# Modulating the opening of a two-block transformer kernel one channel tile at a time

### Which function is being tuned?

```python
s_lat = silu(c); s_ctx = silu(c_ctx)                    # (1, 1024) each
mod_l = s_lat @ w_mod + b_mod                           # w_mod is 1024 x 6144
mod_c = s_ctx @ w_mod + b_mod
sh1, sc1, ... = split(mod_l, 6)                         # shift and scale, 1024 channels each
h  = rms(x, norm1_g) * (1 + sc1) + sh1                  # x: 512 x 1024
hc = rms(ctx, norm1_g) * (1 + csc1) + csh1
p  = h @ w_in                                           # first columns: cq (384), ckv (256), k_pe (32), ...
...
```

### What was edited?

The eight chunks of `w_mod` are cut anew: chunk c holds shift and scale of channel tile c. There are now eight row products, copies, column products and evacuations, each half as wide. Row products of tile 1 stand ahead of the first projection, and those of tiles 2 to 7 lie behind its output tile 1 in the k steps 0 to 5; the column products of tile 1 lie behind the first product of step 0, and those of tiles 2 to 7 behind output tile 3 of the steps 0 to 5. The first weight chunk is loaded behind `mod_in` 0 rather than behind 0 and 1, the second and third behind `mod_in` 3 and 4. The squares of x are summed straight into columns, by products with one column of ones, without the row sums and their copy by ScalarE. The broadcast of the inverse norms comes behind the column products of tile 0, and six `idle_products` stand where eleven stood.

```diff
--- before.py
+++ after.py
@@ -293,13 +293,12 @@
 def make_plan():
     p = Plan()
     s1 = SPLIT0["s1"]
-    p.add("ssqx_rows", by="act", bank=6)
     p.add("ssq_x", by=("rcol_done", 1), bank=5)
-    for g in range(4):
-        p.add("rows", g, by="act", bank=6)
-        if g == 0:
+    for c in range(KD):
+        p.add("rows", c, by="act", bank=6)
+        p.add("mod", c, bank=7)
+        if c == 0:
             p.add("bc_x", by=("pre_done", KD), bank=5)
-        p.add("mod", g, bank=7)
     p.add("ssqc_rows", by="act", bank=6)
     p.add("ssq_cc", by=("rcol_done", 2), bank=7)
     p.add("bc_c", by=("pre_done", 2 * KD), bank=6)
@@ -479,7 +478,7 @@
 
 
 def split_due(c):
-    due = [LAST["split", c - NHL] + 1] if c >= NHL else [(TILE["rows", 0], TILE["rows", 1], TILE["rows", 1] + 1)[c]]
+    due = [LAST["split", c - NHL] + 1] if c >= NHL else [(TILE["rows", 0], TILE["rows", 3], TILE["rows", 4])[c]]
     if c >= SPLIT0["w_in_2"]:
 
         due.append(TILE["gate_e", PAIRS - 1] + 1)
@@ -550,8 +549,7 @@
         sq_c0 = at("sq_c0", R + 88, [P, KD, TC])
         pre = at("pre", R + 96, [P, 2, T])
 
-        mod_in = [at(f"mod_in{i}", R + kb, [P, KD, 2 * P]) for i, kb in enumerate((0, 16, 8, 24, 32, 40, 72, 80))]
-        sum_x = at("sum_x", R + 106, [P, T])
+        mod_in = [at(f"mod_in{i}", R + kb, [P, KD, 2 * P]) for i, kb in enumerate((0, 8, 24, 32, 40, 88, 72, 80))]
         sum_c = at("sum_c", R + 100, [P, TC])
         mod_rows = at("mod_rows", R + 101, [P, 2, T])
         cpad = at("cpad", R + 105, [P, KD, 32])
@@ -688,7 +686,7 @@
             return ex_ring[:, s, :] if s < ring else ex_more[s - ring][:]
 
         psum = nc.alloc_psum_tensor("psum", [P, 8, T], F32)
-        first_pre = psum[:, PLAN.bank[TILE["rows", 0]], :]
+        first_pre = psum[:, PLAN.bank[TILE["ckv", KL - 1]], :]
 
 
         raw_full = [sem(f"raw_full{i}") for i in range(NRAW)]
@@ -828,13 +826,14 @@
                              .rearrange("p (k c) -> p k c", k=KD)).then_inc(modin_full[i], 16)
 
             load_mod(0)
-            load_mod(1)
             load(0, 0)
-            for n in range(1, 3):
-                load(n, n)
-                load_mod(2 * n)
-                load_mod(2 * n + 1)
-            sp.wait_ge(tile_full, TILE["ssqx_rows"] + 1)
+            for i in range(1, 4):
+                load_mod(i)
+            load(1, 1)
+            load_mod(4)
+            load(2, 2)
+            load_mod(5)
+            sp.wait_ge(tile_full, TILE["ssq_x"] + 1)
             load_mod(6)
             load_mod(7)
             sp.dma_start(c0[:], ctx_d).then_inc(ctx_in, 16)
@@ -1018,22 +1017,21 @@
                     last = mm3(o, weights(base, off + i * width, width), x_of(k), i == 0, i == len(ks) - 1)
                 return last
 
-            def mod_rows_tile(g):
-
-                o = open_tile("rows", g)
-                for half in range(2):
-                    pe.wait_ge(modin_full[2 * g + half], 16)
-                    for k in range(KD):
-                        last = mm(o[32 * (k % 4):32 * (k % 4) + 32, half * 2 * P:(half + 1) * 2 * P], cpad[:, k, :],
-                                  mod_in[2 * g + half][:, k, :], start=k < 4, stop=k >= 4)
+            def mod_rows_tile(c):
+
+                o = open_tile("rows", c)
+                pe.wait_ge(modin_full[c], 16)
+                for k in range(KD):
+                    last = mm(o[32 * (k % 4):32 * (k % 4) + 32, 0:2 * P], cpad[:, k, :], mod_in[c][:, k, :],
+                              start=k < 4, stop=k >= 4)
                 done(last)
 
-            def mod_tile(g):
-
-                o = open_tile("mod", g)
-                pe.wait_ge(freed_act, PLAN.freed_count(TILE["rows", g]))
-                for b in range(4):
-                    last = mm(o[:, 2 * b:2 * b + 2], mod_rows[:, g % 2, b * P:(b + 1) * P], col("sel", 0, 2),
+            def mod_tile(c):
+
+                o = open_tile("mod", c)
+                pe.wait_ge(freed_act, PLAN.freed_count(TILE["rows", c]))
+                for b in range(2):
+                    last = mm(o[:, 2 * b:2 * b + 2], mod_rows[:, c % 2, b * P:(b + 1) * P], col("sel", 0, 2),
                               start=True, stop=True)
                 done(last)
 
@@ -1084,21 +1082,21 @@
                 done(last)
 
             idle_products(14, 0)
-            o = open_tile("ssqx_rows")
+            o = open_tile("ssq_x")
             for j in range(KD):
                 pe.wait_ge(sq_done, j // 2 + 1)
-                last = row_sums(o, sq_x0, j)
+                last = columns(o, 0, sq_x0[:, j, :], TT, start=j == 0)
             done(last)
             idle_products(2, 0)
-            sum_columns("ssq_x", "ssqx_rows", sum_x, TT)
             pe.wait_ge(silu_done, 1)
             mod_rows_tile(0)
+            mod_tile(0)
             pe.wait_ge(ident_in, 16)
             o = open_tile("bc_x")
             wait_rcol()
             done(broadcast(o, 0, TT))
-            mod_tile(0)
-            idle_products(11, 0)
+            idle_products(6, 0)
+            mod_rows_tile(1)
 
 
             s1 = SPLIT0["s1"]
@@ -1130,11 +1128,13 @@
                     last = qkv_step(i, k)
                     if k == KD - 1:
                         done(last)
-                    if k % 2 == 0 and k < 6 and i == 2:
-                        mod_rows_tile(k // 2 + 1)
-                    if k % 2 == 1 and k < 7 and i == 0:
-                        mod_tile(k // 2 + 1)
-                    if k == 5 and i == 2:
+                    if k == 0 and i == 0:
+                        mod_tile(1)
+                    if k < KD - 2 and i == 1:
+                        mod_rows_tile(k + 2)
+                    if k < KD - 2 and i == 3:
+                        mod_tile(k + 2)
+                    if k == 5 and i == QL + KL - 1:
                         o = open_tile("ssqc_rows")
                         pe.wait_ge(sq_done, 5)
                         for j in range(KD):
@@ -1877,35 +1877,33 @@
                 act.wait_ge(x_in[i], 16)
                 A(sq_x0[:, 2 * i:2 * i + 2, :], x0[:, 2 * i:2 * i + 2, :], ACT.Square).then_inc(sq_done, 1)
 
-            def rows_copy(g):
-
-                o = take("rows", g)
-                if g >= 2:
-                    full(act, "mod", g - 2)
-                A(mod_rows[:, g % 2, :], o, ACT.Copy).then_inc(freed_act, 1)
+            def rows_copy(c):
+
+                o = take("rows", c)
+                if c >= 2:
+                    full(act, "mod", c - 2)
+                A(mod_rows[:, c % 2, 0:2 * P], o[:, 0:2 * P], ACT.Copy).then_inc(freed_act, 1)
 
             def h_hi_part(j):
                 hi_of_pre(h_hi[:, j, :], first_pre if j == 0 else pre[:, j % 2, :], bias=mod[:, j, 0:1])
 
-            A(sum_x[:], take("ssqx_rows"), ACT.Copy).then_inc(freed_act, 1)
-            for g in range(4):
-                if g == 3:
+            for c in range(KD):
+                if c == KD - 2:
                     act.wait_ge(ctx_in, 16)
                     A(sq_c0[:], c0[:], ACT.Square).then_inc(sq_done, 1)
-                rows_copy(g)
-                if g == 0:
+                rows_copy(c)
+                if c == 0:
                     act.wait_ge(raw_full[0], 16)
                     A(w_hi[:, 0, 0:CH // 2], raw[:, 0, 0:CH // 2], ACT.Copy).then_inc(w_hi_first, 1)
-                for j in range(2 * g, 2 * g + 2):
-                    h_hi_part(j)
-                    if j == 0:
-                        A(w_hi[:, 0, CH // 2:CH], raw[:, 0, CH // 2:CH], ACT.Copy).then_inc(w_hi_done, 1)
-                        nsplit[0] += 1
-                if g == 2:
-                    c, off = s1_kpe
-                    act.wait_ge(w_lo_done, c + 1)
+                h_hi_part(c)
+                if c == 0:
+                    A(w_hi[:, 0, CH // 2:CH], raw[:, 0, CH // 2:CH], ACT.Copy).then_inc(w_hi_done, 1)
+                    nsplit[0] += 1
+                if c == KD - 2:
+                    kc, off = s1_kpe
+                    act.wait_ge(w_lo_done, kc + 1)
                     for part_, w in enumerate((w_hi, w_lo)):
-                        A(w_kpe[:, :, part_, :], w[:, c % NHL, off:off + KD * ROPE].bitcast(F32)
+                        A(w_kpe[:, :, part_, :], w[:, kc % NHL, off:off + KD * ROPE].bitcast(F32)
                           .rearrange("p (k m) -> p k m", k=KD), ACT.Copy).then_inc(kpe_packed, 1)
             A(sum_c[:], take("ssqc_rows")[:, 0:TC], ACT.Copy).then_inc(freed_act, 1)
             for j in range(KD):
@@ -2299,14 +2297,12 @@
 
             V.memset(eps, EPS).then_inc(z_done, 1)
 
-            def mod_evac(g):
-
-                view = lambda t: t.rearrange("p (s m c) -> p s m c", s=2, c=2)
-                b = col("b_mod", 0, 2 * KD).rearrange("p (s m) -> p s m", s=2)[:, :, 2 * g:2 * g + 2].unsqueeze(3)\
-                    .to_broadcast([P, 2, 2, 2])
-                dst = mod[:, 0:2 * KD, :].rearrange("p (s m) c -> p s m c", s=2)[:, :, 2 * g:2 * g + 2, :]
```

(22 more changed lines are left out.)

### What does the profiler show before the change?

How to read it: one execution, slowest core, us unless ns; L and a number is a source line. 1 busy time by engine, 2 the same in 40 slices (tenths; PEclk the granted TensorE clock), 3 DMA queues, 4 the chain that set the end, 5 groups by cost and what they waited for, 6 DMA issues and landing times.

```text
span 1287.4 us, 15355 instructions
## 1 busy us (share of the span) xinstructions
PE 1268.9 (99%) x6128; PEld 932.2 (72%) x6128; DVE 672.0 (52%) x1180; ACT 473.9 (37%) x644; POOL 457.4 (36%) x218
## 2 busy tenths in 40 slices
PE   8999999999999999999999999999999999999998
PEld 5789888766687444434366788888888888888887
DVE  2487996877854443323268448322642541541553
ACT  4353334476333211112156733432441431431343
POOL 3154457177430000000053252444444444444440
PEclk9999999999998999999999999999999999999999
DMA  9534584001157899999952131322132223223101
GB/s 376 231 132 180 210 341 168 33 34 60 72 212 289 330 421 420 421 420 421 422 198 87 66 118 46 131 98 98 66 131 98 89 92 114 71 96 126 66 1 66
DMA packets 33906, 226.98 MB, mean 176 GB/s; under 512 B 3888, under 2 KB 4528, under 8 KB 7856
## 3 DMA queue, kind: packets, MB, share of 16 engines
q1 hardware_dynamic: 31104, 216.63, 43.7%
q10 hardware_dynamic: 1584, 5.24, 1.1%
q0 software_dynamic: 1152, 4.19, 0.9%
HBM read 221.86 MB, written 4.19 MB: 176 GB/s over the span
## 4 chain that ended last, share of the span: by engine, by line
PE 93%; DMA 3%; DVE 2%; ACT 1%; issue 0%; SPq 0%; POOL 0%; DVEq 0%
PE psum L1008 24%; PE psum L1010 23%; PE psum L1009 23%; PE psum L1563 11%; DMA ex_more<-in_stream 2%; PE psum L1333 2%; PE psum L1297 1%; DMA x<-in_x 1%; PE psum L1648 1%; PE psum L1523 1%; PE psum L1548 1%; DVE x L2673 1%; PE psum L1551 1%; PE psum L1027 0%; PE psum L1282 0%
## 5 line engine op out<-in xcount | busy, mean ns | idle before, releaser
L929 POOL TENSOR_TENSOR w_lo<-raw,w_hi 128x1024 fp32r<-128x1024 f32 x79 | 193.1, 2444 | 542.7 <-ACT w_hi L1851 541.2
L1008 PE MATMUL psum<-b_hi,w_hi 128*128 128x512 f32 x608 | 238.1, 392 | 0.1
L1010 PE MATMUL psum<-b_hi,w_lo 128*128 128x512 f32 x608 | 236.7, 389 | 0.0
L1009 PE MATMUL psum<-b_lo,w_hi 128*128 128x512 f32 x608 | 236.6, 389 | 0.0
L931 POOL TENSOR_TENSOR w_lo<-raw,w_hi 128x1024 fp32r<-128x1024 f32 x79 | 198.2, 2509 | 0.0
L1851 ACT ACTIVATE w_hi<-raw 128x2048 fp32r<-128x2048 f32 x80 | 152.6, 1908 | 114.3 <-PE psum L1010 91.4
L1008 PEld LDWEIGHTS psum<-b_hi,w_hi 128*128 128x128 f32 x608 | 114.1, 188 | 30.5 <-issue 5.7
L1010 PEld LDWEIGHTS psum<-b_hi,w_lo 128*128 128x128 f32 x608 | 114.1, 188 | 24.0
L1009 PEld LDWEIGHTS psum<-b_lo,w_hi 128*128 128x128 f32 x608 | 114.2, 188 | 23.3
L1563 PE MATMUL psum<-ex_ring,xe 128*64 128x512 f32 x432 | 95.0, 594 | 0.0
L2671 DVE TENSOR_TENSOR x<-psum,x 128x512 f32<-128x512 f32 x39 | 26.9, 692 | 127.6 <-PE psum L1010 127.6
(11 more groups left out here) (478 smaller groups left out, 2255.6 us busy)
## 6 DMA issues: line engine op xcount, KB each, us to landing
raw<-in_stream SPq DMA_DIRECT2D x97, 1024.0 KB, 4.8
ex_ring<-in_stream SPq DMA_DIRECT2D x78, 1024.0 KB, 20.2
ex_more<-in_stream SPq DMA_DIRECT2D x18, 1024.0 KB, 22.1
mod_in<-in_stream SPq DMA_DIRECT2D x8, 1024.0 KB, 21.5
x<-in_x SPq DMA_DIRECT2D x4, 512.0 KB, 6.3
x<-in_x ACTq DMA_DIRECT2D x1, 2048.0 KB, 7.6
xt<-h2t ACTq DMA_DIRECT2D x8, 256.0 KB, 9.4
out<-y_out SPq DMA_DIRECT2D x4, 512.0 KB, 3.0
```

Of the source, the lines that this page charges most:

```text
L929: nc.gpsimd.tensor_tensor(w_lo[:, slot, w], raw[:, raw_slot, w], w_hi[:, slot, w].bitcast(F32), ALU.subtract)
L1008: mm(o, w[0], x[0], start=start, stop=False)
L1009: mm(o, w[0], x[1], start=False, stop=False)
L1010: return mm(o, w[1], x[0], start=False, stop=stop)
```

### What were the times without the change?

| | before |
|---|---|
| median of three runs | 1290.69 us |
| the profiled execution: its own time | 1290.1 us |
| the profiled execution: its span | 1287.4 us |
| TensorE matmul busy | 1268.9 us (99%) |
| VectorE / ScalarE / GpSimd busy | 672.0 / 473.9 / 457.4 us |
| DMA, mean over the span | 176 GB/s |
| chain that ended last | TensorE 93%, DMA 3%, VectorE 2%, ScalarE 1% |

### Faster or slower?

The kernel needs nearly the same time, 0.38% more.

The changed kernel takes 1295.24 us (median of six runs, 1294.31 to 1298.05), the kernel before 1290.3 us (six runs): a ratio of 1.0038, with a 95% interval of 1.0028 to 1.0049. It is slower by 5 us; the forecast was 1289.2 us with 1291.2 as its upper end. The profiled execution took 1295.45 us, with a span of 1293.3 us against 1287.4.

The account below looks back on a forecast made before the run. TensorE, 99% busy, was taken to bound the kernel. A dense stream starting 3.1 us earlier, less 1.6 us for finer groups, gave a 1.5 us gain: 1289.2 us, range 1287.6 to 1291.2.

Parts of the forecast that it names:

- the price of the sums: In the opening, 64 column-sum instructions at about 0.11 us, done about 14.0 us against 14.56 before: 0.5 us gained.
- The scaling following the broadcast by itself: In the opening, VectorE's first scaling of x directly follows the broadcast, at 17.7 us instead of 19.45.
- the first weights came earlier: In the opening, the first weights land one chunk earlier than 18.24 us, their first half off the path.
- The dense stream: In the first projection, two products (1.4 us) no longer precede a wait; gapless TensorE work starts 3.1 us earlier.
- the cost of the finer groups: Between the first projection's products, smaller row and column groups take 10.4 us for 8.8, costing 1.6 us more.
- The way to the other side: Late second and third chunks stall TensorE 3 to 5 us in steps 2 and 4: 1293.5 us; slower over 0.2%: 0.12.
- TensorE bounds the kernel and a shift of the opening is carried on: Whole kernel: TensorE is 99% busy, almost gapless after the opening, so the first projection's gain lasts, less work between products.

### Why was the prediction wrong?

The main cause is TensorE's clock. Summing x's squares by 64 one-column instructions let the granted clock fall from 1.00 to 0.50 at about 9.5 us, and it came back only at about 26.5 us. Put into the old kernel alone, these sums cost 6.3 us (1296.4 for 1290.12 us); with the row sums put back and all the rest of the change kept, the kernel takes 1290.71 us, 1.0003 of the time before. With seven 512-column products put between the sums the clock stayed at 1.00 and 6.65 us of added work cost next to nothing (1295.71 us); with four it fell, and the kernel took 1301.13 us.

- **The step that failed: the price of the sums.** The prediction counted 64 instructions at 0.11 us and had them done near 14.0 us. The price was right at the full clock (0.10 to 0.12 measured) and was carried over to a stretch that runs at the low one (0.21): the sums were ready at 19.08 us, 5 us late. The prediction took the clock as given, since the kernel before showed 1.00 in every stretch of its opening; it did not ask whether the work that it removed, eight row sums of 512 columns, had a part in that.
- **What the low clock did behind the sums.** Of the 8.3 us by which the first product missed its forecast (28.25 for 19.95), 5.1 are the sums. Row products took 1.94 us for 1.07 and the broadcast 2.05 for 1.13, another 1.8; the products of 128 columns behind the broadcast ran partly at the low clock. The column products of channel tile 0, meant to lie in the shadow of the steps by which VectorE makes the inverse norms, came behind slow row products, and the broadcast, next in TensorE's order, started at 23.35 us, though its input had been ready at 21.5. From there TensorE ran its own work in order without a wait until 28.25 us, so that the 2.08 us of VectorE's gain beside GpSimd's subtraction cost nothing in this kernel.
- **The scaling following the broadcast by itself.** With tile 0's columns and bias ready before the broadcast's end, the first scaling of x was to start with that end, at 17.7 us. This was right only with one more edit. With the row sums put back it began at 19.17 us: the first weights came earlier, as forecast (rounded from 15.64 us instead of 18.24), so GpSimd's subtraction now ran beside VectorE's gain, (1 + scale) times norm1_g on one column, which took 2.31 us. With a gain that reads one tensor as well, the scaling began at 17.84 us, the first product at 20.15, close to the forecast 19.95, and the first projection ended 2.0 us earlier than before the change (0.2 us with the row sums alone put back). So this wait is why the rest of the change gained next to nothing in the trace of its opening. In the time even the kernel without this wait shows no gain clear of noise, 1289.65 for 1290.10 us (a ratio between 0.9986 and 1.0005): in its profiled execution the stores of the result landed 1.2 us later after their issue, and why is open.
- **The dense stream and the cost of the finer groups.** Before, two products stood ahead of a wait for the low half of the first weights; this wait was to go, and it did. The finer groups were to cost 1.6 us, and it was near to that. Before, 39.2 us lay between a dense start (24.48 less 1.4 for the two products ahead of the wait) and the end of the projection; after, 40.57 us (28.25 to 68.82), 1.4 more.
- **The way to the other side.** Late second and third chunks were named as the way to 1293.5 us. TensorE never waited for them in the changed kernel, so that it ended at 1295.24 us is no support for this rival.
- **TensorE bounds the kernel and a shift of the opening is carried on.** Right: 6.4 us later at the first product, 6.5 at the end of the first projection, 5.9 in the span. Two later waits for a stream of weights (`ex_more`), 1.7 us in all instead of 2.5, took up most of the difference.

The Trainium skill, "TensorE: Matmul & The Clock Gate", section "What's actually happening", ties the clock to how busy the engine has been recently and gives it two levels, which agree with this trace (1.00 and 0.50). Read by the profile's busy column the rule would have kept the clock here, since that column was full (6.00 of 6.00 us) while the clock was 0.54 and 0.50; the measurement decides, and a full busy column is no sign of a full clock.

### What carries over to other kernels?

Before wide products are replaced by many with one column, ask what holds TensorE's clock while they run, and look at the granted clock by stretch as the first thing behind such a change: here a saving priced at 0.5 us cost 6.3. A price per instruction belongs to the clock at which it was measured. And work that is moved earlier on one engine can land on another's short operation: see what runs beside it at its new place.

### What did the runs show of the hardware?

The clock fell with no gap in TensorE's work: from 9.00 to 18.90 us the changed kernel issued 48 one-column instructions back to back, each behind a load of 128 columns of weights, and the clock was 0.50 from 9.5 us on. In the kernel before with these sums alone there was no wait ahead of them either (64 in a row from 7.20 us), and the clock fell at about 10.4. In the changed kernel with the row sums of 512 columns put back, waits of up to 1.14 us between them left it at 1.00. In the changed kernel as it is the clock rose again at about 26.5 us, after row products of 256 columns, the broadcast and products of 128 columns.

A VectorE operation on one column, the gain, took 2.31 us in place of 0.16 to 0.21 while GpSimd subtracted one tensor from another, when it read two tensors from SBUF; with one tensor and a scalar column it took 0.21 us beside the same subtraction. VectorE's scaling of x, which reads one of its two tensors from PSUM, was not held in the kernel before (0.76 us at 19.45, inside GpSimd's 19.38 to 21.75). The Trainium skill, "SBUF — State Buffer", section "Who interferes with whom", says that a VectorE instruction with two SBUF inputs contends with a GpSimd instruction that reads SBUF, and that one with at most one SBUF input does not, outside the modes in which it uses two ports; these rows agree.

A float32 product of 512 columns on a full set of weights took 0.95 us at the full clock, where the four instructions of two row sums, which use 32 columns of weights each, took 1.05 us together. So the price of one form did not hold for another with the same number of moving columns.
